# Group-norm statistics of a gated MLP: from one chunk at a time to one batch per tile

### What does this kernel compute?

```python
def layer_norm(x, g):
    xf = x.astype(jnp.float32)
    mu = jnp.mean(xf, axis=-1, keepdims=True)
    var = jnp.mean(jnp.square(xf - mu), axis=-1, keepdims=True)
    return ((xf - mu) * lax.rsqrt(var + EPS) * g.astype(jnp.float32)).astype(x.dtype)

# in mixer_ab: s = 4096 tokens, A_GROUPS = 4, A_GROUP_DIM = 128
    va = layer_norm(jax.nn.gelu(va, approximate=False).reshape(bn, s, A_GROUPS, A_GROUP_DIM), a_vnorm_g)
    ...
    f = jnp.einsum("gts,bcsgd->bctgd", ws, va) + a_spatial_b.T[None, None, :, :, None]
    ya = (ua * f).reshape(bn, s, A_WIDTH)
```

### What does the change do?

The Square with its own output buffer and its reduction become sixteen activations per tile, one for each chunk and group, which square 128 columns into a scratch buffer and deliver their sum (`accum_out`) into a column of `small`. The sums of all four chunks are collected, 16 columns of each kind, and mean, variance, Ln, Exp and bias are computed once per tile on 128x16. The four chunks' GELU outputs stay in their buffers until then; the normalising activations and the multiplications follow after it. The statistics get separate buffers for the scheduler, and `small` grows from 64 to 96 columns.

```diff
--- before.py
+++ after.py
@@ -368,8 +368,11 @@
     b_posf = Buf("posf")
     yhalo = kb.sb("yhalo", [128, 8, 30], BF16)
     b_yhalo = [Buf(f"yhalo{c}") for c in range(8)]
-    small = kb.sb("small", [128, 64], F32)
+    small = kb.sb("small", [128, 96], F32)
     b_small = Buf("small")
+    b_s1 = [Buf(f"s1_{i}") for i in range(4)]
+    b_s2 = [Buf(f"s2_{i}") for i in range(4)]
+    b_sm, b_sv, b_snb = Buf("sm"), Buf("sv"), Buf("snb")
     rstd_t = kb.sb("rstd_t", [128, T], F32)
     b_rstd_t = Buf("rstd_t")
     ln_mu = kb.sb("ln_mu", [128, T], F32)
@@ -528,7 +531,7 @@
         return bank, b_bank
 
     def arena_barrier():
-        kb.memset(small[:, 60:61], 0.0, [b_small] + arena_bufs)
+        kb.memset(small[:, 90:91], 0.0, [b_small] + arena_bufs)
 
     def dbg_dump(stage, t):
         if dbg:
@@ -597,30 +600,34 @@
             bank, b_bank = proj_fm(sl, b_sl, 512, fc * 128, hT, b_hT)
             kb.act(ua[:, fc, :], bank[:, :], AF.Gelu, [b_bank], [b_ua[fc]])
         sl, b_sl = get_w("win512", [(8, 512, 0, 512, wk[:, :, 512:1024], None)])
+        S1, S2, M_, V_ = small[:, 0:16], small[:, 16:32], small[:, 32:48], small[:, 48:64]
+        kb.memset(S2, 0.0, b_s2)
+        vgs = []
         for tc in range(4):
             bank, b_bank = proj_tm(sl, b_sl, tc, hT, b_hT)
             vg, b_vg = tmpf()
             kb.act(vg[:, :], bank[:, :], AF.Gelu, [b_bank], [b_vg])
-            sq, b_sq = tmpf()
-            kb.act(sq[:, :], vg[:, :], AF.Square, [b_vg], [b_sq])
-            o = 8 * tc
-            sm = small[:, o:o + 8]
-            kb.add("dve", lambda e, sm=sm, vg=vg: e.tensor_reduce(
-                out=sm[:, 0:4], in_=vg[:, :].rearrange("p (g d) -> p g d", g=4), axis=AX.X, op=ALU.add),
-                [b_vg], [b_small])
-            kb.add("dve", lambda e, sm=sm, sq=sq: e.tensor_reduce(
-                out=sm[:, 4:8], in_=sq[:, :].rearrange("p (g d) -> p g d", g=4), axis=AX.X, op=ALU.add),
-                [b_sq], [b_small])
-            sm2 = small[:, 32 + o: 32 + o + 8]
-            kb.ts(sm2[:, 0:4], sm[:, 0:4], 1.0 / 128.0, None, ALU.mult, None, [b_small], [b_small])
-            kb.tt(sm2[:, 4:8], sm2[:, 0:4], sm2[:, 0:4], ALU.mult, [b_small], [b_small])
-            kb.stt(sm[:, 4:8], sm[:, 4:8], 1.0 / 128.0, sm2[:, 4:8], ALU.mult, ALU.subtract, [b_small], [b_small])
-            kb.act(sm[:, 4:8], sm[:, 4:8], AF.Ln, [b_small, b_cols], [b_small], bias=col("eps"))
-            kb.act(sm[:, 4:8], sm[:, 4:8], AF.Exp, [b_small], [b_small], scale=-0.5)
-            kb.stt(sm[:, 0:4], sm2[:, 0:4], -1.0, sm[:, 4:8], ALU.mult, ALU.mult, [b_small], [b_small])
+            kb.add("dve", lambda e, tc=tc, vg=vg: e.tensor_reduce(
+                out=small[:, tc * 4:(tc + 1) * 4], in_=vg[:, :].rearrange("p (g d) -> p g d", g=4), axis=AX.X,
+                op=ALU.add), [b_vg], [b_s1[tc]])
             for g in range(4):
-                kb.act(vg[:, g * 128:(g + 1) * 128], vg[:, g * 128:(g + 1) * 128], AF.Identity, [b_vg, b_small], [b_vg],
-                       scale=sm[:, 4 + g:5 + g], bias=sm[:, g:g + 1])
+                junk, b_junk = tmpb()
+                kb.add("act", lambda e, tc=tc, g=g, vg=vg, junk=junk: e.activation(
+                    out=junk[:, 0:128], in_=vg[:, g * 128:(g + 1) * 128], func=AF.Square,
+                    accum_out=small[:, 16 + tc * 4 + g: 17 + tc * 4 + g]), [b_vg], [b_junk, b_s2[tc]])
+            vgs.append((vg, b_vg))
+        kb.ts(M_, S1, 1.0 / 128.0, None, ALU.mult, None, b_s1, [b_sm])
+        kb.tt(V_, M_, M_, ALU.mult, [b_sm], [b_sv])
+        kb.stt(V_, S2, 1.0 / 128.0, V_, ALU.mult, ALU.subtract, b_s2 + [b_sv], [b_sv])
+        kb.act(V_, V_, AF.Ln, [b_sv, b_cols], [b_sv], bias=col("eps"))
+        kb.act(V_, V_, AF.Exp, [b_sv], [b_sv], scale=-0.5)
+        kb.stt(S1, M_, -1.0, V_, ALU.mult, ALU.mult, [b_sm, b_sv] + b_s1, [b_snb])
+        for tc in range(4):
+            vg, b_vg = vgs[tc]
+            for g in range(4):
+                o = tc * 4 + g
+                kb.act(vg[:, g * 128:(g + 1) * 128], vg[:, g * 128:(g + 1) * 128], AF.Identity,
+                       [b_vg, b_sv, b_snb], [b_vg], scale=small[:, 48 + o:49 + o], bias=small[:, o:o + 1])
             kb.tt(vn[:, tc, :], vg[:, :], rows[:, 0:512], ALU.mult, [b_vg, b_rows], [b_vn[tc]])
         slq, b_slq = get_w("win1024", [(8, 512, 0, 512, wk[:, :, 1024:1536], None)])
         slk, b_slk = get_w("win1536", [(8, 512, 0, 512, wk[:, :, 1536:2048], None)])
```

### Where does the old version spend its time?

How to read it: one execution, slowest core, us unless ns; L and a number is a source line. 1 busy time by engine, 2 the same in 40 slices (tenths; PEclk the granted TensorE clock), 3 DMA queues, 4 the chain that set the end, 5 groups by cost and what they waited for, 6 DMA issues and landing times.

```text
span 5502.4 us, 63892 instructions; the slowest of 8 cores (5429.8 to 5502.4 us)
## 1 busy us (share of the span) xinstructions
PE 4297.4 (78%) x19984; PEld 1882.5 (34%) x19984; DVE 2375.0 (43%) x3878; ACT 2528.3 (46%) x5290; POOL 91.5 (2%) x105
## 2 busy tenths in 40 slices
PE   1478776788868978689778888688796897978979
PEld 1133322433324333233324333243332433334324
DVE  0325362371733626353543717326263453534425
ACT  0335263462743635553554627436365454544425
POOL 1001010000000000000000000000000000000000
PEclk9859987599875989679885898859896698766778
DMA  9839697133332424124242233324242242412323
GB/s 169 142 73 202 167 171 186 48 114 136 109 109 62 146 107 163 57 98 146 100 147 60 103 143 103 115 67 153 100 144 78 78 146 99 163 44 80 136 84 138
DMA packets 261720, 644.12 MB, mean 117 GB/s; under 512 B 13200, under 2 KB 183056, under 8 KB 200848
## 3 DMA queue, kind: packets, MB, share of 16 engines
q1 hardware_dynamic: 150208, 566.64, 30.0%
q0 software_dynamic: 111184, 73.41, 10.8%
HBM read 630.49 MB, written 82.90 MB: 130 GB/s over the span
## 4 chain that ended last, share of the span: by engine, by line
PE 49%; DVE 17%; ACT 12%; issue 11%; DMA 10%; DVEq 0%; SPq 0%; ACTq 0%; POOL 0%; POOLq 0%
PE p_pb L230 44%; DVE s_acc L246 7%; PE p_pb L228 5%; DMA s_slab<-ada_w 3%; DVE s_tf L238 3%; DVE s_arena L238 3%; ACT s_zs L234 2%; DMA s_slab<-down_w 2%; ACT s_tf L235 2%; ACT L235 1%; DMA s_slab<-up_w 1%; ACT s_tb L235 1%; DMA wscr<-s_slab 1%; DVE s_tf L246 1%; DMA s_xt<-xT 1%
## 5 line engine op out<-in xcount | busy, mean ns | idle before, releaser
L230 PE MATMUL p_pb<-s_hT,s_slab 128*128 128x512 bf16 x7936 | 2037.2, 411 | 460.0 <-ACT s_hT L235 244.0
L230 PEld LDWEIGHTS p_pb<-s_hT,s_slab 128*128 128x128 bf16 x7936 | 795.9, 103 | 1679.6 <-issue 1062.4
L246 DVE SCALAR_TENSOR_TENSOR s_acc<-s_zs,s_cols,s_acc 128x512 f32<-128x512 f32 x1408 | 1050.3, 750 | 284.1 <-ACT s_halo L234 208.4
L230 PE MATMUL p_pb<-s_arena,s_slab 128*128 128x512 bf16 x4800 | 1110.4, 393 | 42.8 <-DMA s_slab<-down_w 33.9
L230 PEld LDWEIGHTS p_pb<-s_arena,s_slab 128*128 128x128 bf16 x4800 | 478.6, 100 | 651.3 <-issue 200.8
L234 ACT ACTIVATE s_tb<-s_xt 128x512 bf16<-128x512 f32 x256 | 159.7, 629 | 1076.2 <-DVE s_xt L246 394.8
L235 ACT ACTIVATE s_acc<-p_pb,s_cols 128x512 f32<-128x512 f32 x704 | 546.6, 776 | 57.8 <-DVE s_arena L238 57.8
L230 PE MATMUL p_pb<-s_tb,s_cbf 128*128 128x512 bf16 (+1 forms) x544 | 207.4, 433 | 393.2 <-ACT s_tb L234 177.1
L246 DVE SCALAR_TENSOR_TENSOR s_xt<-p_pb,s_modc,s_xt 128x512 f32<-128x512 f32 x256 | 192.3, 751 | 651.9 <-PE p_pb L230 651.9
L234 ACT ACTIVATE s_zs<-p_pb 128x512 f32<-128x512 f32 x704 | 421.6, 599 | 105.7 <-PE p_pb L230 103.8
L234 ACT ACTIVATE s_tb<-p_pb 128x512 bf16<-128x512 f32 (+4 forms) x408 | 231.5, 590 | 469.3 <-PE p_pb L230 459.3
(11 more groups left out here) (83 smaller groups left out, 2563.1 us busy)
## 6 DMA issues: line engine op xcount, KB each, us to landing
s_slab<-wscr SPq DMA_DIRECT2D x413, 1024.0 KB, 5.0
wscr<-s_slab SPq DMA_DIRECT2D x59, 1024.0 KB, 8.4
s_slab<-ada_w POOLq DMA_DIRECT2D x24, 1024.0 KB, 18.5
s_slab<-up_w POOLq DMA_DIRECT2D x44, 512.0 KB, 14.1
s_xt<-xT SPq DMA_DIRECT2D x64, 256.0 KB, 6.1
outT<-s_xt SPq DMA_DIRECT2D x64, 256.0 KB, 6.9
s_slab<-down_w POOLq DMA_DIRECT2D x16, 704.0 KB, 14.7
s_arena<-v_scr SPq DMA_DIRECT2D x42, 260.0 KB, 4.0
```

Of the source, the lines that this page charges most:

```text
L230: return self.add("pe", lambda e: e.matmul(out, lhsT=lhsT, rhs=rhs, start=start, stop=stop), r, w)
L246: return self.add(eng, lambda e: e.scalar_tensor_tensor(out=out, in0=in0, scalar=scalar, in1=in1, op0=op0, op1=op1), r, w)
```

### How fast was the old version?

| | |
|---|---|
| time before, median of 2 runs | 5643.13 us (5458.32 to 5827.94) |
| profiled execution | 5503.98 us |
| its span, slowest core | 5502.4 us |
| PE busy | 4297.4 us (78%) |
| ACT busy | 2528.3 us (46%) |
| DVE busy | 2375.0 us (43%) |
| chain that ended last | PE 49%, DVE 17%, ACT 12%, issue 11%, DMA 10% |

### What was predicted before the run?

A serial chain through ScalarE and VectorE was taken to bound the gMLP value stage, with TensorE waiting. Per tile 34.5 us fall to about 25, 76 us over eight; from some 5475 us this gives 5400 us, range 5335 to 5470.

### What happened to the run time?

| | before | after |
|---|---|---|
| median | 5542.34 us (5437.77 to 5827.94, 10 runs) | 5355.59 us (5339.69 to 5669.73, 13 runs) |
| ratio, 95% interval | | 0.98 (0.9767 to 0.9834) |
| profiled execution | 5503.98 us | 5353.09 us |
| value stage, sum of 8 tiles (core 7) | 277.1 us | 172.6 us |

The medians hold executions in which the cores of one die were granted a lower clock; the ratio leaves them out, and it is the ratio that counts: 2.0% faster, with an interval from 1.7% to 2.3%. The value stage is counted from a tile's first reduction on VectorE to the end of its last multiplication into `vn`. Its sum over the tiles was 277.1 or 277.2 us on each of the cores 3 to 7 before, and 172.6 or 172.7 us on each of the cores 2 to 7 after.

A forecast was written before the change was run, and what follows sets the result against it.

The forecast's parts named there:

- Where it acts and that it lies on the path: gMLP value stage: ScalarE and VectorE's serial chain sets the pace, TensorE waits for its end; all 76 us on the path.
- The table loads: Value stage on ScalarE: six table loads go per tile, 7.7 us, as one statistics trip replaces four.
- The size of the gain: Value stage: 9.5 us less per tile, 76 us over eight tiles.
- The 25 us forecast for the stage after the change: Value stage per tile: GELUs 2.8 us, squares 9.9, statistics trip 3.2, normalising activations 9.0; about 25 against 34.5.
- the price of a 128-column square with its sum: ScalarE's sixteen accumulating squares per tile: 0.55 to 0.7 us each, about 9.9 us together, shown directly by no row.
- The statistics trip: Value stage, once per tile after the change: statistics with their table load, about 3.2 us.
- the sixteen normalising activations: Value stage on ScalarE, per tile: 0.56 us each, about 9.0 us together.
- the caveat: First tile's value stage: part of its gain may vanish behind its weight loads; no size given.
- The fused square sum: Value stage on ScalarE: sixteen squares of 128 columns with a sum put in, counted as about 9.9 us per tile.
- The rival: Value stage: accumulating squares over 1.2 us each eat the gain; with q and k held back about 5500 us; no separate chance.
- The forecast's middle: Whole kernel: 5400 us, from some 5475 us taken as the undisturbed time before and 76 us saved.

### Why was the prediction right?

**The main cause.** Of four trips per tile through the statistics three are gone. A trip is two table loads of 1.28 us, the wait of ScalarE for VectorE before the first of them, and Ln and Exp with the wait for the bias behind them. Two orders of taking the change apart give the same sum. With the batching alone, the squares and reductions left as they were, the eight stages together fell from 277.1 to 153.0 us, 5.2 us for each of the 24 trips saved; the accumulating squares then put 19.6 us back, which makes the 172.6 us of the whole change. With the accumulating squares alone they fell to 272.3 us, and batching from there saved 99.7 us, 4.2 us a trip: a trip is cheaper there because ScalarE, busy with its squares, waits 0.4 us for VectorE where it waited 1.8; with the batching alone up to 0.4 us of that come back as waits for TensorE before the next GELU. With statistics after every chunk, every two chunks and once per tile the stage took 34.0, 25.7 and 21.6 us, the accumulating squares being the same in all three. The 104.5 us that the stages lost are nearly the whole difference in the time, which came to 0.98 of before (0.9767 to 0.9834), some 109 us by that ratio.

**Where it acts and that it lies on the path: right.** The forecast held that ScalarE's chain sets the end of this stage and that every microsecond taken from it counts. From the second tile on the stretches between the stages were as long as before, on core 7 602.3 and 601.2, 597.8 and 598.5, 615.0 and 616.8 us, so what the stage lost the whole lost. Nor did TensorE work faster elsewhere: in these three its granted clock was the same before and after, 0.85, 0.85 and 0.84.

**The table loads: right.** Six fewer per tile were forecast, and the records show 48 fewer in all, 137 before and 89 after. They are 61.6 us at 1.28 us each, 59% of the 104.5 us that the stages lost. When the kernel before was run with Ln and Exp left out of the statistics and Identity in their place, so that seven loads left each stage and the waits stayed, the eight stages lost 73.0 us, 1.30 us for each of the 56 loads, and the profiled execution took 5370.34 us. The Trainium skill, "ScalarE: Activation LUTs", section "Table sets: the hidden batching unit", gives the rule behind it, to batch activations by table set and not by function; the two traces agree, with 48 loads saved by doing just that. Its section "What ACT_TABLE_LOAD costs" puts a switch at about 2.66 us with a drain of 1.38 us; no such drain shows here: in the kernel before the normalising activations end at 2237.47, the load starts at 2237.49 and the GELU at 2238.78, and the run with the loads taken out gave 1.30 us for each.

**The size of the gain: in the range, but forecast too small by over a quarter.** Forecast were 9.5 us per tile and 76 in all; it was 13.1 per tile, 104.5 in the stages. The stage of before had been read rightly, 34.5 us per tile. The 25 us forecast for the stage after the change were too many: it took 21.6. The step that was mis-sized is the price of a 128-column square with its sum, 0.55 to 0.7 us in the forecast and 0.62 in its sum. No row of before showed one. It is a square of 0.31 us and a reading of 0.19 us that begins before the square's record ends; the squares follow each other at 0.49 us, and four of them with the step to the next GELU took 1.78 us, 0.45 us each and below the forecast's lower bound. That is 2.8 us less per tile than forecast. The statistics trip took 2.6 us, not 3.2, and the sixteen normalising activations 8.7, not 9.0.

**The first tile: the caveat is not borne out.** The forecast said that part of the first tile's gain may vanish behind its weight loads. The stretch between the first and the second stage, with the DMA engines busy for 0.8 of it, differs more from core to core than between the kernels: 685.7 to 722.8 us before and 686.0 to 711.8 after, 700.6 and 698.2 on average over the 8 cores. No loss of the first tile's 13 us shows in it, and a single core would mislead: on core 7 the stretch is 20.0 us longer after the change, on core 4 it is 9.6 us shorter.

**The fused square sum is not the gain.** The forecast counted it as a cost, and beside the single batch it is one. With the single batch but the old wide Square and reduction, the kernel took 0.9751 of before (0.9705 to 0.9798) and its profiled execution 5324.07 us, so the batching alone does at least as well as the whole, and its stage was 2.5 us shorter, 19.1 us against 21.6. With the accumulating squares but statistics per chunk it took 5452.5 us, as before the change. In that run ScalarE's work in a stage rose from 24.0 to 27.9 us, while the stage fell by only 0.6 us: the fused sum saves a wait for VectorE and pays for it with ScalarE's own time.

**The rival.** The forecast's strongest other way was accumulating squares of over 1.2 us each, which would have eaten the gain and left about 5500 us. At 0.45 us each they were far from that.

**The chances and the middle.** Within 2% was given 0.81 and over 2% faster 0.15; the ratio came out at the border itself, 0.98 with an interval that reaches to both sides, so it settles neither. The forecast's middle, 5400 us, was too high for two reasons that add up: the gain in the stages, 104.5 us where 76 were forecast, 22 of the 28 us between them by the price of the squares, and the time before, taken as 5475 us where the median of seven later runs was 5453.69. The measured 5355.59 us lie 21 us above the lower end of the range: the range was wide enough for both, and not more than that.

### What carries over to other kernels?

Where an in-order engine alternates between functions of two activation tables, count the trips, not the operations: here each trip cost 4.2 to 5.2 us on the path, and collecting four chunks' statistics removed three of four. Before a reduction is fused into the activation, see which engine sets the stage: when ScalarE does and VectorE waits, four accumulating narrow squares in place of one wide one load the wrong engine, and the wide Square with its reduction, collected in one batch, had the shorter stage, by 2.5 us. A wait and a table load behind it added up here, since the load was not taken forward into the wait. And a stretch that is compared before and after a change should be read on all cores before a difference on one is explained.

### What did the runs show of the hardware?

- An activation with a summed output leaves two records, the activation (309 ns for 128 columns) and a reading of the accumulator (186 ns), and four such pairs occupy ScalarE for 1.88 us, from 2202.45 to 2204.33, where one 512-column square takes 0.63.
- A table load of 1.28 us is not begun during the wait for the operand of the activation that needs it: in the kernel before it starts 1.81 us after ScalarE fell idle, and without it the same wait is there, 1.88 us. Whether the engine or the order of the instructions in the program holds it back, no run shows.
- After 13 us of idleness TensorE's next eight matmuls of 512 columns took 3.62 us in both kernels (0.45 us each), while 32 such matmuls that followed others without a pause took 7.07 us (0.22 us each) at the start of the value stage before. Between the chunks of the kernel before, after pauses of 4.69 and 5.56 us, eight took 3.27 and 3.57 us. On core 7 the mean granted clock of the fourth tile's stage rose from 0.64 to 0.77 with the change, at no gain in itself, since ScalarE sets the stage's end.
